# Gate biases added by TensorE from one partition, and the gate chain placed behind the products of u

### What is the reference?

```python
g = pc[..., OFF_G:OFF_BR] + b_gates          # 4 kinds x 4 heads: input and forget gates, both directions
h_f, s_f = mlstm_scan(q, k, v, g[0], jax.nn.log_sigmoid(g[1]), init[0])
h_b, s_b = mlstm_scan(flip(q), flip(k), flip(v), flip(g[2]), flip(jax.nn.log_sigmoid(g[3])), init[1])
...
logf = jax.nn.log_sigmoid(f_logit.astype(jnp.float32) + fox_bf[l].astype(jnp.float32))
...
g_logits = (hf @ wg).astype(jnp.float32) + bg.astype(jnp.float32)
e_logits = ((hf @ we).astype(jnp.float32) + be.astype(jnp.float32)).reshape(-1, N_GROUPS, EXPERTS_PER_GROUP)
```

### What does the change do?

The bias row `rowb` is loaded to one partition instead of being broadcast to 128, and is added by TensorE: a product of a row of ones with the bias row opens each sum of the gates, and of the second block's forget gates. The router's biases get a product of their own beside the sums, which VectorE then adds from PSUM. The chain of the mLSTM's gates moves: its sums and transposes on TensorE now stand behind the last product of u and ahead of q, and q waits until VectorE has copied the turned forget gates (`rows_v` 4). On VectorE the chain stands among the folds of u, on ScalarE behind the copies of u. The rows of the scans get other places in R6, and the transposed gates other banks (0, 1, 2 instead of 1, 2, 3).

```diff
-        rowb = sb("rowb", P, 64)
+        rowb = sb("rowb", 1, 64)
...
-                sp.dma_start(rowb[:, 0:16], A["b_gates"].rearrange("a g h -> a (g h)").broadcast_to([P, 16])).then_inc(sem("rowb_in"), 16)
-                sp.dma_start(rowb[:, 16:24], A["fox_bf_2"].broadcast_to([P, 8])).then_inc(sem("rowb_in"), 16)
...
+                sp.dma_start(rowb[0:1, 0:16], A["b_gates"].rearrange("a g h -> a (g h)")).then_inc(sem("rowb_in"), 16)
+                sp.dma_start(rowb[0:1, 16:24], A["fox_bf_2"]).then_inc(sem("rowb_in"), 16)
...
# ScalarE
-            def u_copies(which, quarter):
+            for which, quarter in (("P1", "11"), ("P6", "12"), ("P7", "22"), ("P4", "21")):
                 for half in range(2):
                     act.wait_ge(sem("seven_mm"), seven_done("u", which, half))
                     act.activation(u_quarters[quarter][:, half, :], bank_half("u", 0, half), ACT.Copy).then_inc(sem("quarter_ev"), 1)
 
-            u_copies("P1", "11")
             act.wait_ge(sem("gate_v"), 1)
             act.activation(absf, gts[:, :, :, 1, :], ACT.Abs).then_inc(sem("gate_s"), 1)
             act.wait_ge(*reached("gate_s", 1))
             act.activation(absf, absf, ACT.Exp, scale=-1.0).then_inc(sem("gate_s"), 1)
             act.wait_ge(*reached("gate_s", 2))
             act.activation(lnp, absf, ACT.Ln, bias=1.0).then_inc(sem("gate_s"), 1)
-            u_copies("P6", "12")
             act.wait_ge(*reached("rows_mm", 1))
-            act.activation(ig_r[:, 0:T], PS[2][0:36, :], ACT.Copy).then_inc(sem("rows_s"), 1)
-            u_copies("P7", "22")
-            u_copies("P4", "21")
+            act.activation(ig_r[:, 0:T], PS[1][0:36, :], ACT.Copy).then_inc(sem("rows_s"), 1)
# VectorE
+            add_u("11", 1, "P2", 2)
+            last_weight_sum("u", s2_u)
+            add_u("22", 2, "P5", 6)
+            add_u("12", 2, "P3", 4)
+            dve.wait_ge(sem("quarter_ev"), u_ev + 8)
+            dve.wait_ge(sem("quarter_add"), u_add + 3)
+            fold_u(2)
+            fold_u(3)
             dve.wait_ge(sem("tok_zero"), 2)
-            dve.wait_ge(sem("rowb_in"), 64)
             dve.wait_ge(*reached("gate_mm", 1))
-            nc.vector.tensor_tensor(SM[:, 1024:1120].rearrange("p (t n) -> p t n", t=TA), PS[0][:, 0:96].rearrange("p (t n) -> p t n", t=TA),
-                                    rowb[:, 0:16].unsqueeze(1).broadcast_to([P, TA, 16]), ALU.add).then_inc(sem("gate_v"), 1)
+            nc.vector.tensor_copy(gts, PS[0][:, 0:96].rearrange("p (t e c h) -> p t e c h", t=TA, e=2, c=2)).then_inc(sem("gate_v"), 1)
             dve.wait_ge(sem("gate_v"), 1)
             f_pre = gts[:, :, :, 1, :]
             nc.vector.tensor_scalar(minf, f_pre, 0.0, None, ALU.min).then_inc(sem("gate_v"), 1)
             nc.vector.tensor_copy(tok_ig[:, :, :, 0:4], gts[:, :, :, 0, :]).then_inc(sem("gate_v"), 1)
-            add_u("11", 1, "P2", 2)
-            last_weight_sum("u", s2_u)
+            fold_u(0)
+            fold_u(1)
             dve.wait_ge(sem("gate_v"), 3)
             dve.wait_ge(*reached("gate_s", 3))
             nc.vector.tensor_tensor(tok_lf[:, :, :, 0:4], minf, lnp, ALU.subtract).then_inc(sem("gate_v"), 1)
-            add_u("22", 2, "P5", 6)
+
+            nc.vector.memset(cum_r, 0.0).then_inc(sem("rows_v"), 1)
+            nc.vector.memset(zero_r, 0.0).then_inc(sem("rows_v"), 1)
             dve.wait_ge(*reached("rows_mm", 1))
-            nc.vector.tensor_copy(lf_r[:, 0:T], PS[1][0:36, :]).then_inc(sem("rows_v"), 1)
-            nc.vector.tensor_copy(lf_r[:, T:T + TC], PS[3][0:36, 0:256]).then_inc(sem("rows_v"), 1)
-            nc.vector.tensor_copy(ig_r[:, T:T + TC], PS[3][0:36, 256:512]).then_inc(sem("ig_ctx"), 1)
-            nc.vector.memset(zero_r, 0.0).then_inc(sem("rows_v"), 1)
-            add_u("12", 2, "P3", 4)
-            dve.wait_ge(sem("quarter_ev"), u_ev + 8)
-            dve.wait_ge(sem("quarter_add"), u_add + 3)
-            for g in (2, 3, 0, 1):
-                fold_u(g)
-            dve.wait_ge(*reached("u_fold", 12))
-            nc.vector.memset(cum_r, 0.0).then_inc(sem("rows_v"), 1)
+            nc.vector.tensor_copy(lf_r[:, 0:T], PS[0][0:36, :]).then_inc(sem("rows_v"), 1)
+            nc.vector.tensor_copy(lf_r[:, T:T + TC], PS[2][0:36, 0:256]).then_inc(sem("rows_v"), 1)
+            nc.vector.tensor_copy(ig_r[:, T:T + TC], PS[2][0:36, 256:512]).then_inc(sem("ig_ctx"), 1)
...
# VectorE, second block: forget gates, and the router
-            nc.vector.tensor_tensor(f_tok, PS[7][:, 0:32].rearrange("p (t h) -> p t h", t=TT), rowb[:, 16:24].unsqueeze(1).broadcast_to([P, TT, FOX_H]), ALU.add).then_inc(sem("f_v"), 1)
+            nc.vector.tensor_copy(f_tok, PS[7][:, 0:32].rearrange("p (t h) -> p t h", t=TT)).then_inc(sem("f_v"), 1)
...
-            tt(rt["log"], rt["log"], rowb[:, 24:44].unsqueeze(1).broadcast_to([P, TT, 20]), ALU.add)
+            tt(rt["log"], rt["log"], PS[1][:, 80:100].unsqueeze(1).broadcast_to([P, TT, 20]), ALU.add)
...
# TensorE
-            def thin_sum(dst, parts, tiles, n, copied):
+            def thin_sum(dst, parts, tiles, n, copied, bias=None):
 
                 pe.wait_ge(sem("thin_ev"), copied)
                 for t in range(tiles):
-                    ins = product(dst[:, n * t:n * (t + 1)], [(parts[:, 128 * t:128 * (t + 1)], fold[:, 0:n])])
+                    first = [] if bias is None else [(ones[0:1, :], bias)]
+                    ins = product(dst[:, n * t:n * (t + 1)], first + [(parts[:, 128 * t:128 * (t + 1)], fold[:, 0:n])])
                 return ins
...
+            pe.wait_ge(sem("rowb_in"), 64)
             thin_product([(take(6, "thin_ev", 1), slice(0, T)), (take(7, "thin_ev", 2), slice(T, T + TC))], 0)
-            def gates_summed():
-                thin_sum(take(0, "gate_v", 1), thin_gates, TA, 16, 2).then_inc(sem("gate_mm"), 1)
-
-            def gates_turned():
-                pe.wait_ge(sem("gate_v"), 4)
...
             seven("u", "normed", normed_in, normed_sums, s1_u, s2_u,
...
-                   "P4": [(sem("quarter_ev"), ev + 5 + half) for half in range(2)], "P3": [(sem("quarter_add"), add + 2)] * 2},
-                  behind={"P1": gates_summed, "P5": gates_turned})
+                   "P4": [(sem("quarter_ev"), ev + 5 + half) for half in range(2)], "P3": [(sem("quarter_add"), add + 2)] * 2})
+            thin_sum(take(0, "gate_v", 1), thin_gates, TA, 16, 2, rowb[0:1, 0:16]).then_inc(sem("gate_mm"), 1)
+            pe.wait_ge(sem("gate_v"), 4)
+            b0, b1, b2 = take(0, "rows_v", 4), take(1, "rows_s", 1), take(2, "ig_ctx", 1)
+            for t in range(TA):
...
+                nc.tensor.transpose(lf_dst, tok_lf2[:, t, 0:36], ident)
+                ins = nc.tensor.transpose(ig_dst, tok_ig2[:, t, 0:36], ident)
+            ins.then_inc(sem("rows_mm"), 1)
+            pe.wait_ge(sem("rows_v"), 4)
             w = weights("q", KD)
             wait_weights(pe, "q")
...
-            thin_sum(take(7, "f_v", 1), thin, TT, 8, 4).then_inc(sem("f_mm"), 1)
+            thin_sum(take(7, "f_v", 1), thin, TT, 8, 4, rowb[0:1, 16:24]).then_inc(sem("f_mm"), 1)
...
             b = take(1, "g_v", 2)
+            nc.tensor.matmul(b[:, 80:100], ones[0:1, :], rowb[0:1, 24:44], start=True, stop=True)
             thin_sum(b, thin, TT, 20, 5).then_inc(sem("rl_mm"), 1)
```

More of the change, by code:

```diff
@@ L277, in build @@
         tok_ig = SM[:, 1664:2048].rearrange("p (t e r) -> p t e r", t=TA, e=2)
[L278 to L283, removed]
+        lf_r = R6[0:36, 0:768]
+        ig_r = R6[0:36, 768:1536]
+        cum_r = R6[0:36, 1536:2304]
+        a_r = R6[0:36, 2304:3072]
+        zero_r = R6[0:36, 3072:3584]
+        mm_r = R6[0:36, 3584:4096]
         wa_r = SM[0:36, 2048:2304]
@@ L586, in small_weights @@
                 sp.dma_start(moe_gain, A["norm_moe_g_2"].rearrange("a (p k) -> p (a k)", p=P)).then_inc(sem("moe_gain_in"), 16)
-                sp.dma_start(rowb[:, 0:16], A["b_gates"].rearrange("a g h -> a (g h)").broadcast_to([P, 16])).then_inc(sem("rowb_in"), 16)
-                sp.dma_start(rowb[:, 16:24], A["fox_bf_2"].broadcast_to([P, 8])).then_inc(sem("rowb_in"), 16)
-                sp.dma_start(rowb[:, 24:28], A["router_group_b_2"].broadcast_to([P, 4])).then_inc(sem("rowb_in"), 16)
-                sp.dma_start(rowb[:, 28:44], A["router_expert_b_2"].broadcast_to([P, 16])).then_inc(sem("rowb_in"), 16)
+                sp.dma_start(rowb[0:1, 0:16], A["b_gates"].rearrange("a g h -> a (g h)")).then_inc(sem("rowb_in"), 16)
+                sp.dma_start(rowb[0:1, 16:24], A["fox_bf_2"]).then_inc(sem("rowb_in"), 16)
+                sp.dma_start(rowb[0:1, 24:28], A["router_group_b_2"]).then_inc(sem("rowb_in"), 16)
+                sp.dma_start(rowb[0:1, 28:44], A["router_expert_b_2"]).then_inc(sem("rowb_in"), 16)
                 c = 0
@@ L2329, in _ @@
                   {"P6": [(sem("quarter_ev"), ev + 1 + half) for half in range(2)], "P7": [(sem("quarter_ev"), ev + 3 + half) for half in range(2)],
```

(10 more changed lines are left out.)

### What does the profiler show before the change?

The page is one execution under the profiler, slowest core; times in us unless marked ns, Lnnn a source line. Parts: engine busy times, 40 slices in busy tenths (PEclk is TensorE's granted clock), DMA queues, the critical chain, the costliest instruction groups (busy, mean ns, idle before and its releaser), DMA issues. The chain is left out here.

```text
span 1810.7 us, 21428 instructions
## 1 busy us (share of the span) xinstructions
PE 1699.1 (94%) x8565; PEld 951.7 (53%) x8565; DVE 720.3 (40%) x1329; ACT 409.7 (23%) x758; POOL 21.9 (1%) x29
## 2 busy tenths in 40 slices
PE   6999999999999999999999899999899999878987
PEld 4576565558875444344434334434368664454542
DVE  4636424656544011102111229935262424351425
ACT  5121213442133101010100030136531023310112
POOL 0000000000000000000000000000000000000001
PEclk9999999999999999999999999999999999988999
DMA  9411455111326999999999912210012231269874
GB/s 364 150 65 47 156 194 186 47 70 50 137 93 269 418 419 420 426 423 419 420 426 422 380 56 93 93 47 29 18 56 84 93 140 70 105 263 364 318 267 174
DMA packets 89502, 374.37 MB, mean 207 GB/s; under 512 B 10364, under 2 KB 10700, under 8 KB 74316
## 3 DMA queue, kind: packets, MB, share of 16 engines
q1 hardware_dynamic: 82652, 350.16, 49.3%
q10 hardware_dynamic: 3712, 12.06, 1.7%
q0 software_dynamic: 3056, 11.01, 1.7%
HBM read 466.53 MB, written 10.49 MB: 263 GB/s over the span
## 5 line engine op out<-in xcount | busy, mean ns | idle before, releaser
L2156 PE MATMUL bank<-H,weight_slots 128*128 128x512 f32 (+1 forms) x704 | 283.9, 561 | 3.5 <-ACT H L777 2.9
L2156 PEld LDWEIGHTS bank<-H,weight_slots 128*128 128x128 f32 x704 | 134.7, 193 | 146.4 <-issue 141.2
L2574 PE MATMUL bank<-weight_slots,SM 128*64 128x512 f32 x640 | 143.9, 595 | 9.4 <-DMA weight_slots<-in_w_up_e 9.4
L2257 PE MATMUL bank<-R,weight_slots 128*128 128x256 f32 x560 | 123.9, 380 | 0.0
L2602 PE MATMUL bank<-weight_slots,SM 128*64 128x512 f32 x384 | 114.6, 609 | 3.7 <-DMA weight_slots<-in_w_down_e 3.7
L2156 PE MATMUL bank<-R 128*128 128x128 f32 (+2 forms) x784 | 106.1, 289 | 9.5 <-DVE R L2008 6.2
L2257 PEld LDWEIGHTS bank<-R,weight_slots 128*128 128x128 f32 x560 | 106.0, 190 | 15.7 <-issue 1.5
L2914 PE MATMUL bank<-weight_slots,SM 128*32 128x256 f32 x1536 | 90.8, 391 | 19.2 <-DMA weight_slots<-in_expert_w_up 9.8
L2156 PEld LDWEIGHTS bank<-R 128*128 128x128 f32 x784 | 95.8, 197 | 13.7 <-DVE R L2005 6.3
L2574 PEld LDWEIGHTS bank<-weight_slots,SM 128*64 128x64 f32 x640 | 45.4, 137 | 104.2 <-issue 84.1
L1705 DVE TENSOR_TENSOR R<-SM,bank 128x512 f32<-128x512 f32 x16 | 11.0, 687 | 217.7 <-PE bank L2574 217.7
(11 more groups left out here) (502 smaller groups left out, 2109.1 us busy)
## 6 DMA issues: line engine op xcount, KB each, us to landing
weight_slots<-in_expert_w_gate SPq DMA_DIRECT2D x51, 1024.0 KB
weight_slots<-in_expert_w_up SPq DMA_DIRECT2D x51, 1024.0 KB
R<-in_expert_w_down SPq DMA_DIRECT2D x51, 1024.0 KB
weight_slots<-in_w_up_e SPq DMA_DIRECT2D x24, 2048.0 KB, 17.3
weight_slots<-in_w_down_e SPq DMA_DIRECT2D x24, 2048.0 KB, 23.7
weight_slots<-in_w_in SPq DMA_DIRECT2D x18, 2048.0 KB, 9.7
weight_slots<-in_w_gate_e SPq DMA_DIRECT2D x16, 2048.0 KB, 17.0
weight_slots<-in_w_ada SPq DMA_DIRECT2D x12, 2048.0 KB, 10.9
```

Of the source, the lines that this page charges most:

```text
L2156: ins = nc.tensor.matmul(dst, lhsT, rhs, start=(i == 0), stop=(i == len(pairs) - 1))
L2257: ins = nc.tensor.matmul(bank_half(name, i, half)[:, TC * tile:TC * (tile + 1)], lhs[:, kk, m:m + 128], rhs[:, kk, :], start=(begins and k ...
L2574: ins = nc.tensor.matmul(b[64 * half:64 * half + 64, :], xs[:, 4 * rows + k, 64 * e:64 * e + 64], w[k][:, 512 * half:512 * half + 512], st ...
```

### How long did it take before?

| | before |
|---|---|
| time, median of 3 runs | 1812.52 us (1811.23 to 1816.2) |
| the profiled execution's own time | 1812.52 us |
| its span | 1810.7 us |
| mean granted TensorE clock | 0.979 |
| TensorE busy | 1699.1 us (94%) |
| VectorE busy | 720.3 us (40%) |
| ScalarE busy | 409.7 us (23%) |

### What did the forecast say?

TensorE was taken as the bound; 7.1 us for the uncovered chain, 1.0 us for the forget gates' bias products and little or nothing elsewhere made 8.1 us more, 1820.6 us; predicted 1820.5 us, range 1816.5 to 1824.5.

### Did it help?

The edit cost 0.77% of the run time.

| | before | after |
|---|---|---|
| time, median of 11 runs | 1812.52 us (1808.28 to 1816.2) | 1825.5 us (1817.05 to 1834.65) |
| ratio, 95% interval | | 1.0077 (1.006 to 1.0094) |
| span of the profiled execution | 1810.7 us | 1825.3 us |
| mean granted TensorE clock | 0.979 | 0.972 |
| TensorE busy | 1699.1 us | 1712.9 us |

The kernel became slower by 13.0 us between the medians, where 8.1 us were forecast; the range ended at 1824.5 us. The ratio is taken over more executions than the medians (26 of the changed kernel) and is not their quotient, which is 1.0072; by it the kernel is slower by 0.77% (0.60% to 0.94%). One execution of the changed kernel, 1865.35 us at a mean granted clock of 0.928, is a slow one and is left out of both.

A forecast was written before the change was run, and what follows sets the result against it.

The forecast's parts named there:

- TensorE bound, and the chain uncovered: Between u and q: no TensorE work covers the moved gate chain; q starts 10.0 us behind u, adding 7.1 us.
- the two waits it named: Between u and q: TensorE waits for VectorE's subtraction, ending at 7.15 us, and 1.0 us for the copies of lf.
- The prediction's sum: From u's last product: sums, gate copy to Ln 3.65, subtraction 0.20, turns 1.73, lf copies 1.0; q at 10.0 us.
- long idle times: Between 125 and 190 us: VectorE and ScalarE have long idle times while TensorE is busy in every stretch.
- The price of a small product: Gates' sums behind u: 24 instructions at 0.127 us, 3.05 us; VectorE starts at 3.3 us.
- The clock: Between 125 and 190 us: TensorE at granted clock 1.00; durations taken from the old trace, no clock fall counted.
- The forget gates: Second block's forget gates: bias products are 8 more instructions, costing 1.0 us.
- Nothing from the loads, nothing from the router, nothing given back by VectorE: Saved load packets give nothing; router's bias products cost 0.1 us or are hidden; VectorE's 5 us lead at q gives nothing.
- A later stage swallows the delay: In a later stage paced by weights the delay disappears; time stays at 1813 us; chance of the same time 0.14.

### Why the prediction had the direction and not the size

**The main cause of the measured outcome.** The change made the kernel 13.0 us slower (1812.52 to 1825.5 us, ratio 1.0077, 1.006 to 1.0094), and it did so by two things of about the same size, each of which also lowered TensorE's clock. With only the gate chain moved behind u and the biases left as they were, the kernel took 1822.76 us, ratio 1.0041 (1.0027 to 1.0055). With only the bias products and the chain left inside u, it took 1822.32 us, ratio 1.0039 (1.0025 to 1.0053). Moving the chain leaves TensorE, busy without a gap there before, waiting 4.12 us for the gates and 1.20 us for the copies. The bias products double two runs of small products. Behind either the granted TensorE clock fell to 0.50 for some microseconds. With large products that nobody reads laid into TensorE's waits and its runs of small products, the changed kernel's mean granted clock rose from 0.9732 to 0.9780 over all executions, and its ratio fell from 1.0077 to 1.0042.

**TensorE bound, and the chain uncovered: right.** The prediction said that nothing of TensorE would cover the chain and that q would start 10.0 us behind u, 7.1 us more in all. The trace of the changed kernel shows the two waits it named, for VectorE's subtraction and for the copies. With the placement alone and TensorE's waits filled with large products, so that the clock stayed at 1.00, q started 9.2 us behind u and the stretch from u to the end of q grew by 6.6 us. The prediction's sum, with the 12 instructions of the sums that this kernel has (1.44 us) in place of 24 (3.05 us) and the 0.85 us of the large product ahead of them, gives 9.2 us for it. The sum of latencies was therefore sound for a TensorE at full clock. Two of its readings were off without moving it: its terms add up to 9.9 us and not 10.0, and before the change VectorE started 0.3 us behind the end of the sums (131.78 to 132.09), not 0.2. And VectorE did not have long idle times throughout: from 155 on, under q, it was busy 4.75 of 5 us.

**The price of a small product: too low.** The prediction took 0.127 us for each of the instructions of the sums, from the 1.52 us of weight loads of 12 instructions before the change, all over 128 rows (counted from the first of them to the next product they took 1.44 us, 0.12 each). With products over one row and over 128 rows in turn, each product (two instructions) starts 0.32 us behind the one before, 0.16 us an instruction. The 24 of the gates took 3.8 us inside u instead of 3.05, and in the changed kernel VectorE read them 4.35 us behind u (151.23 to 155.58) instead of 3.3. With the bias products spread over 128 rows that distance was 0.22 us. The Trainium skill, "TensorE: Matmul & The Clock Gate", section "Why this matters for your kernels", says that a single product over 32 rows takes the same time as one over 128. No run here has few rows throughout; one row in turn with 128 rows was slower than 128 rows throughout, 0.32 us against 0.22 us, and for such a sequence the measurement decides.

**The clock: the step that failed, with the largest part of the miss.** Every term of the sum was priced at the granted clock of 1.00 that the kernel before had at these places, and the work that the change left TensorE there was no longer the same work. In the changed kernel the clock stood at 0.50 from about 154.6 to 168.3 us. The transposes took 2.7 us instead of 1.42, and q's 64 instructions 30.0 us instead of 27.6 (153.92 to 181.48 before): 3.7 us in these two. From u to the end of q the profiled executions differ by 12.2 us where 7.1 were forecast; of the 5.1 us between, these are 3.7, the dearer sums some 1.1, and 0.3 is u itself, which gave back 2.6 us for the chain it lost and not 2.86. Filling TensorE's waits in the kernel with the placement alone took 3.2 us off the same stretch, with the clock at 1.00 throughout: q's instructions took 27.7 us instead of 29.7 and the transposes with the wait behind them 2.7 us instead of 3.9. That is the price of the fall there. The Trainium skill, same page, section "What's actually happening", says that a monitor sets the clock to one of two levels by how busy the engine has recently been. The trace agrees that there are two levels, 0.50 and 1.00; the rows add that the fall came while TensorE was counted busy with small products (busy 1.47 of 1.50 us, clock 0.71).

**The forget gates: 1.0 us forecast, 4.8 us measured.** The prediction counted 8 more instructions at 0.127 us. They cost 2.3 us at clock 1.00 (with one large product among them), and 4.8 us where the clock fell; the fall began among them, and the large products behind ran on at 0.50. Eight small instructions of 1.0 us in the kernel before and in that with the placement alone left the clock at 1.00; sixteen, 2.1 to 3.2 us long, behind the same 0.7 us of waiting, came with a fall in the profiled execution of each of the three kernels that had them unbroken. Two kernels with a large product in the middle of the sixteen had none.

**Nothing from the loads, nothing from the router, nothing given back by VectorE: right.** The changed kernel starts u at 126.86 us, 0.13 us from before, with 568 fewer packets on the main queue (82,652 to 82,084). TensorE is 16.9 us behind at the router's first small product (1573.26 before, 1590.15 after, where the router's bias product of 0.33 us comes first) and 16.8 us behind the sums (1596.00, 1612.82).

**A later stage swallows the delay: a little of it.** The prediction gave this as the strongest way to an unchanged time. Behind the router TensorE waits for the experts' weights, 22.5 us in all before and 18.7 us after, and the delay went from 16.8 us there to 14.6 us at the end, with one fall of the clock more in the changed kernel. So 2.2 us of it went, and the rest stayed. This is read from two executions; no run tested it.

**How much of the 13.0 us is the clock.** The changed kernel with large products that nobody reads in its waits and its small runs took 1820.57 us, ratio 1.0042 (1.0028 to 1.0057), 0.35% less than without them. The two intervals do not meet, and the mean granted clock over all executions rose with it, from 0.9732 (26 executions) to 0.9780 (11), more than the kernel before had beside them (0.9768). The two were timed apart, each against the kernel before. This makes falls of the clock about half of the measured slowdown, and more by what the added products cost themselves, which was not timed. That 0.42% (7.6 us of 1814.28) lies near the 8.1 us that the prediction summed at full clock is in part luck: this kernel has the added products, and its profiled execution was not at full clock throughout. Nor does the gain settle where it lies: the one profiled execution of that kernel still has a fall among the gates' sums and is shorter only at the forget gates, and with one half of the change alone, the same additions shortened their stretches by 3.2 us and by 2.7 us, and raised the mean clock (0.9742 to 0.9768, 0.9744 to 0.9764), without a gain in the timed ratio that the intervals, 0.14% to 0.20% to either side, could show. Falls of the clock in other stages differ from execution to execution by 1.7 us and more; whether keeping one out makes another likelier stays open. With only the bias products, too, no fall was expected inside u, where TensorE never idles, and there was one.

### What carries over to other kernels?

A chain of small steps on other engines that lies between large products costs the bounding engine only its own instructions; behind them it costs its whole latency. Before pricing such a move at the durations of the old trace, ask which work kept the clock up there: a run of small products of some microseconds, or a wait, can let it fall, and the large products behind it pay. A bias that an idle VectorE adds for nothing should not become instructions of a TensorE that is never idle.

### What did the runs show of the hardware that was not expected?

- The granted clock fell while TensorE was busy without a gap: behind 24 small instructions of 3.8 us inside u (132.38 to 136.17) it was 0.59 from 136.4 to 138.0, then 0.50. With one large product behind each eighth small instruction it stayed at 1.00 in the profiled execution of that kernel, but a fall came among the same mixed run in the changed kernel.
- With fp32 products over one row and over 128 rows in turn, 128 columns of weights and 16 moving columns, an instruction started every 0.16 us; over 128 rows alone every 0.11 us. A product is two instructions.
